# Two norms behind attention, each in an early and a late part

**Trace summary.** The page is one execution under the profiler, slowest core; times in us unless marked ns, Lnnn a source line. Parts: engine busy times, 40 slices in busy tenths (PEclk is TensorE's granted clock), DMA queues, the critical chain, the costliest instruction groups (busy, mean ns, idle before and its releaser), DMA issues. The chain is left out here.

```text
span 2789.8 us, 37305 instructions
## 1 busy us (share of the span) xinstructions
PE 2667.5 (96%) x14205; PEld 2186.5 (78%) x14209; DVE 1814.7 (65%) x3216; ACT 1078.7 (39%) x1732; POOL 897.8 (32%) x462
## 2 busy tenths in 40 slices
PE   8998998889989999999899999999999999999999
PEld 5776774333477878878788899999999988888887
DVE  7959432111141538429775099998988967889888
ACT  3225734223243322137643233334555533333333
POOL 0011122222224330121120357886322234455542
PEclk9996999999999999999999999999999999999999
DMA  8830048999633345300232147886799799999995
GB/s 349 312 119 1 1 156 325 389 412 368 255 136 121 136 175 186 131 31 1 108 105 93 61 141 249 299 295 219 246 308 322 287 361 391 377 396 391 389 409 218
DMA packets 135472, 646.34 MB, mean 232 GB/s; under 512 B 21536, under 2 KB 22432, under 8 KB 91040
## 3 DMA queue, kind: packets, MB, share of 16 engines
q1 hardware_dynamic: 86224, 485.11, 46.2%
q0 software_dynamic: 48384, 158.38, 15.1%
q10 hardware_dynamic: 720, 0.96, 0.1%
HBM read 620.25 MB, written 75.50 MB: 249 GB/s over the span
## 5 line engine op out<-in xcount | busy, mean ns | idle before, releaser
L195 PE MATMUL psum<-h_hi,w_hi 128*128 128x384 f32 (+1 forms) x1808 | 666.2, 368 | 20.4 <-DVE h_lo L575 4.4
L197 PE MATMUL psum<-h_hi,w_lo 128*128 128x384 f32 (+1 forms) x1808 | 652.5, 361 | 0.0
L196 PE MATMUL psum<-h_lo,w_hi 128*128 128x384 f32 (+1 forms) x1808 | 652.1, 361 | 0.0
L176 POOL TENSOR_TENSOR w_lo<-ring,w_hi 128x2048 fp32r<-128x2048 f32 x39 | 182.7, 4684 | 753.0 <-ACT w_hi L169 569.8
L195 PEld LDWEIGHTS psum<-h_hi,w_hi 128*128 128x128 f32 x1808 | 342.5, 189 | 56.8 <-issue 22.5
L197 PEld LDWEIGHTS psum<-h_hi,w_lo 128*128 128x128 f32 x1808 | 341.8, 189 | 33.9
L196 PEld LDWEIGHTS psum<-h_lo,w_hi 128*128 128x128 f32 x1808 | 342.7, 190 | 32.4 <-issue 1.9
L2700 ACT ACTIVATE w_hi<-ring 128x2048 fp32r<-128x2048 f32 x127 | 242.5, 1910 | 215.0 <-PE psum L197 195.9
L195 PE MATMUL psum<-w_hi,a_hi 128*128 128x512 f32 x768 | 300.4, 391 | 4.7 <-DVE w_lo L2708 3.9
L197 PE MATMUL psum<-w_hi,a_lo 128*128 128x512 f32 x768 | 299.4, 390 | 0.0
L196 PE MATMUL psum<-w_lo,a_hi 128*128 128x512 f32 x768 | 299.3, 390 | 0.0
(11 more groups left out here) (512 smaller groups left out, 4666.6 us busy)
## 6 DMA issues: line engine op xcount, KB each, us to landing
ring<-in_weights SPq DMA_DIRECT2D x199, 1024.0 KB, 7.2
w_expert_in<-in_experts_in SPq DMA_DIRECT2D x32, 2048.0 KB, 11.9
hid_dram<-hid_acts SPq DMA_DIRECT2D x64, 384.0 KB, 5.1
gates_dram<-block_gates SPq DMA_DIRECT2D x24, 1024.0 KB, 12.4
hid_tiles<-hid_dram SPq DMA_DIRECT2D x62, 384.0 KB, 7.6
gate_tiles<-gates_dram SPq DMA_DIRECT2D x15, 1536.0 KB, 13.1
o<-in_ada_later SPq DMA_DIRECT2D x16, 1024.0 KB, 6.6
w_expert_down<-in_experts_down SPq DMA_DIRECT2D x16, 1024.0 KB, 12.0
```

Source lines behind the costliest of these rows:

```text
L176: eng.tensor_tensor(lo, slot(k, n), hi.bitcast(F32), ALU.subtract).then_inc(k.w_ready, 1)
L195: k.nc.tensor.matmul(out, hi, x_hi, start=start, stop=False)
L196: k.nc.tensor.matmul(out, hi, x_lo, start=False, stop=False)
L197: return k.nc.tensor.matmul(out, lo, x_hi, start=False, stop=stop)
```

**Starting point.**

| | us |
|---|---|
| median of three runs | 2790.2 |
| lowest, highest | 2789.42, 2796.99 |
| profiled execution, device time | 2791.78 |
| its span | 2789.8 |
| TensorE busy in the span | 2667.5 (96%) |
| VectorE busy | 1814.7 (65%) |
| ScalarE busy | 1078.7 (39%) |
| GpSimd busy | 897.8 (32%) |

**Computes.**

```python
def first_block(x, c, ...):
        h = rms_norm(x, g_mix[l]) * (1.0 + scale_m) + shift_m
        x = x + gate_m * hybrid_mixer(h, w_in[l], ...)
        h = rms_norm(x, g_ffn[l]) * (1.0 + scale_f) + shift_f
        x = x + gate_f * hierarchical_moe(h, ...)
...
def hybrid_mixer(h, w_in, b_forget, g_out_a, g_out_b, w_out):
    ...
    o = jnp.concatenate([rms_norm(oa, g_out_a), rms_norm(ob, g_out_b)], axis=-1)
    return o @ w_out
...
def mix_branches(q, k_all, v_all, z, gate_logits, lam, lam_init, subln_g, ...):
    o = diff_attention(q, k_all, v_all, lam)
    o = rmsnorm(o, subln_g) * (1.0 - lam_init)
    y_attn = o.reshape(B, L, ATTN_OUT) @ w_branch_attn
    y_sgu = spatial_gating(...) @ w_branch_sgu
    g_attn, g_sgu = jnp.split(jax.nn.sigmoid(gate_logits), 2, axis=-1)
    return (g_attn * y_attn + g_sgu * y_sgu) @ w_out
```

**Modification.** The groups of each norm (the two halves of the first mixer, the eight heads of the second) are divided into an early part, whose attention is finished before the last units (the forgetting half; heads 0 to 6), and a late part (the sparse half; head 7). The early part's sums, root, scaling and transposes are put into the attention's block; the root's table load moves there with them. The late part's transposes come between two steps of the first products, at step 2 and step 5, and eight small matmuls are put ahead of the first products. In the first mixer the DMA of the triangle ("before") becomes the second of its block and needs no wait for the rows to be read. ScalarE makes the high part of a mixer's second weight tile ahead of the late chunks' high parts. In the second mixer the high parts of the next three tiles come at c = 0, 3 and 6 of the mixed branch and no longer at c = 2, 4 and 6. The tables of the norm now lie in tensors that exist anyway.

```diff
@@ -410,17 +410,19 @@
     mm.then_inc(done, 1)
-def first_products(k, pe, outs, tile, source, done, ready):
+def first_products(k, pe, outs, tile, source, done, norm, turn_late_at):
     wait_split(k, pe, tile)
     hi, lo = parts(k, tile)
-    for kc in range(KC):
-        ready(min(kc + 1, KC - 1))
+    for step, kc in enumerate(norm.order):
+        if step == turn_late_at:
+            norm.turn_late(pe)
+        norm.split(pe, max(step, 1))
         for c, out in enumerate(outs):
             at = (c * KC + kc) * P
-            mm = split_products(k, out, hi[:, at:at + P], lo[:, at:at + P], source[0][:, kc], source[1][:, kc], kc == 0, kc == KC - 1)
-            if kc == KC - 1:
+            mm = split_products(k, out, hi[:, at:at + P], lo[:, at:at + P], source[0][:, kc], source[1][:, kc], step == 0, step == KC - 1)
+            if step == KC - 1:
                 mm.then_inc(done, 1)
@@ -657,6 +659,7 @@
     per_unit = choices // first_sparse
     assert choices == per_unit * first_sparse
     DEEP = 3
+    norm = k.norm = HeadNorm(k, k.squares[:], k.head_total, k.vecs[:, G_OUT:G_OUT + KC], range(1, 2), ((3,), (2, 3)))
     def new_keys(q):
         return q < 2 or q >= index_pairs and (pairs[q - index_pairs][0] == 1 or q < index_pairs + first_sparse // TT + 2)
@@ -801,6 +804,7 @@
                         turn(t - 2)
                     if t >= DEEP:
                         weigh(t - DEEP)
+                norm.turn_early(pe)
             @block.vector
             def _(dve):
@@ -889,6 +893,13 @@
                             choose(per_unit * t + c)
                     if t > DEEP:
                         normalise(t - DEEP - 1)
+                    if t == n:
+                        dve.wait_ge(square_done, 2 * first_sparse)
+                        norm.sum_early(dve)
+                    if t == n + 1:
+                        norm.invert_early(dve)
+                        for i in norm.by_vector(norm.early_by_scalar):
+                            norm.scale_by_vector(i, norm.early)
             @block.gpsimd
             def _(pool):
@@ -973,7 +984,14 @@
                         p, i = units[t]
                         if i == 1 and p < len(pairs) - 1:
                             split(index_pairs + p + 1)
-                    if t > DEEP + 1:
+                    if t == n:
+                        norm.load_root()
+                        norm.root_early(act)
+                    if t == n + 1:
+                        square(t - DEEP - 3)
+                    if t == n + 3:
+                        norm.scale_early_by_scalar(act)
+                    if t > DEEP + 1 and t != n:
                         square(t - DEEP - 2)
     k.again = [Again(square_done, 2 * n), Again(exped, 2 * n)] + [
         Again(sem, n) for sem in (scored, maxed, turned, turned_copied, weighed)] + [Again(out_copied, n - first_sparse)]
@@ -983,69 +1001,141 @@
 class HeadNorm:
...
+    def __init__(self, k, squares, total, gain, early, by_scalar, gain_scale=1.0):
+        self.k, self.squares, self.total, self.gain, self.gain_scale = k, squares, total, gain, gain_scale
+        self.early_by_scalar, self.late_by_scalar = by_scalar
         self.turn, k.head_norms = k.head_norms, k.head_norms + 1
...
+        self.groups = squares.shape[2]
+        self.width = D // self.groups
+        per_group = KC // self.groups
+        self.early, self.late = early, range(early.stop, self.groups) if early.start == 0 else range(0, early.start)
+        self.order = [g * per_group + c for part in (self.early, self.late) for g in part for c in range(per_group)]
+        self.n_early = len(self.early) * per_group
+        self.gains, self.idle = k.head_gains, k.head_idle
+    def part(self, view, groups):
+        return view[:, :, groups.start:groups.stop]
+    def rows(self, t, groups):
+        return self.k.o[:, t, groups.start * self.width:groups.stop * self.width].rearrange("p (g n) -> p g n", g=len(groups))
+    def sum_squares(self, groups):
+        nc, total = self.k.nc, self.part(self.total, groups)
+        if self.squares.shape[-1] > 1:
+            self.k.vstep(nc.vector.tensor_reduce(total, self.part(self.squares, groups), AX.X, ALU.add))
+        nc.vector.tensor_scalar(total, total, 1.0 / self.width, EPS, ALU.mult, ALU.add).then_inc(self.k.head_norm_sems[0], 1)
+    def invert(self, dve, groups, half):
+        std_ready, rooted = self.k.head_norm_sems[0], self.k.head_norm_sems[5]
+        total = self.part(self.total, groups)
+        dve.wait_ge(rooted, 2 * self.turn + half + 1)
+        self.k.nc.vector.reciprocal(total, total).then_inc(std_ready, 1)
+        dve.wait_ge(std_ready, 4 * self.turn + 2 * half + 2)
+    def scale_by_vector(self, t, groups):
+        rows = self.rows(t, groups)
+        rstd = self.part(self.total, groups)[:, t].unsqueeze(2).broadcast_to([P, len(groups), self.width])
+        self.k.nc.vector.tensor_tensor(rows, rows, rstd, ALU.mult).then_inc(self.k.head_norm_sems[1][self.turn], 1)
+    def scale_by_scalar(self, t, groups):
+        for g in groups:
+            part = self.k.o[:, t, g * self.width:(g + 1) * self.width]
+            ins = self.k.nc.scalar.activation(part, part, ACT.Copy, scale=self.total[:, t, g:g + 1])
+        ins.then_inc(self.k.head_norm_sems[2][self.turn], 1)
+    def by_vector(self, by_scalar):
+        return [t for t in range(TT) if t not in by_scalar]
+    def sum_early(self, dve):
+        self.sum_squares(self.early)
+        self.k.vstep(self.k.nc.vector.tensor_scalar(self.gains, self.gain, self.gain_scale, None, ALU.mult))
+    def invert_early(self, dve):
+        self.invert(dve, self.early, 0)
+    def load_root(self):
+        self.k.nc.scalar.activation(self.idle, self.k.eps[:, 0:1], ACT.Sqrt)
+    def root(self, act, groups, half):
+        std_ready, rooted = self.k.head_norm_sems[0], self.k.head_norm_sems[5]
+        total = self.part(self.total, groups)
+        act.wait_ge(std_ready, 4 * self.turn + 2 * half + 1)
+        self.k.nc.scalar.activation(total, total, ACT.Sqrt).then_inc(rooted, 1)
+    def root_early(self, act):
+        self.root(act, self.early, 0)
+    def scale_early_by_scalar(self, act):
+        act.wait_ge(self.k.head_norm_sems[0], 4 * self.turn + 2)
+        for t in self.early_by_scalar:
+            self.scale_by_scalar(t, self.early)
+    def turn_rows(self, pe, chunks, by_scalar, scaled_earlier):
+        k, nc = self.k, self.k.nc
+        _std_ready, scaled, scaled_by_scalar, turned, _copied, _rooted = k.head_norm_sems
+        by_vector = self.by_vector(by_scalar)
+        order = (*by_vector, *by_scalar)
+        for t in order:
+            if t in by_vector:
+                pe.wait_ge(scaled[self.turn], scaled_earlier[0] + by_vector.index(t) + 1)
+            else:
+                pe.wait_ge(scaled_by_scalar[self.turn], scaled_earlier[1] + by_scalar.index(t) + 1)
+            for c in chunks:
+                mm = nc.tensor.transpose(k.psum[:, self.order.index(c), t * P:(t + 1) * P], k.o[:, t, c * P:(c + 1) * P], k.ident[:])
+                if t == order[-1]:
+                    mm.then_inc(turned, 1)
+    def turn_early(self, pe):
+        self.turn_rows(pe, self.order[:self.n_early], self.early_by_scalar, (0, 0))
+    def turn_late(self, pe):
+        self.turn_rows(pe, self.order[self.n_early:], self.late_by_scalar, (TT - len(self.early_by_scalar), len(self.early_by_scalar)))
+    def begin(self, split):
+        self.parts, self.high_turn, self.k.activations = split, self.k.activations, self.k.activations + 1
     def vector(self, dve):
...
+        k, nc = self.k, self.k.nc
+        def low(step):
+            c = self.order[step]
+            dve.wait_ge(k.activation_high, KC * self.high_turn + step + 1)
+            nc.vector.scalar_tensor_tensor(self.parts[1][:, c], k.psum[:, step], self.gains[:, c:c + 1], self.parts[0][:, c].bitcast(F32),
+                                           ALU.mult, ALU.subtract).then_inc(k.head_norm_sems[4], 1)
+        self.sum_squares(self.late)
+        low(0)
+        low(1)
+        self.invert(dve, self.late, 1)
+        for t in self.by_vector(self.late_by_scalar):
+            self.scale_by_vector(t, self.late)
+        for step in range(2, KC):
+            low(step)
+    def scalar(self, act, between):
+        k, nc = self.k, self.k.nc
+        def high(step):
+            c = self.order[step]
+            act.wait_ge(k.head_norm_sems[3], KC * self.turn + step + 1)
+            nc.scalar.activation(self.parts[0][:, c], k.psum[:, step], ACT.Copy, scale=self.gains[:, c:c + 1]).then_inc(k.activation_high, 1)
+        high(0)
+        high(1)
+        self.root(act, self.late, 1)
+        if self.late_by_scalar:
+            act.wait_ge(k.head_norm_sems[0], 4 * self.turn + 4)
+        for t in self.late_by_scalar:
+            self.scale_by_scalar(t, self.late)
+        for step in range(2, self.n_early):
+            high(step)
+        between()
```

(59 more changed lines are left out.)

**Effect.** Change in run time: -0.45%.

The changed kernel took 2777.59 us (median of seven runs, 2774.65 to 2780.80), against 2789.64 us before; the ratio is 0.9955, with a 95% interval of 0.9944 to 0.9965. That is 12.05 us less (about 9.8 to 15.6 by the interval). The forecast was 2782.0 us with a range down to 2778.0, so the kernel came out faster than the whole range, by 0.4 us. The profiled execution took 2775.89 us, its span was 2774.1 us.

A forecast was written before the change was run, and what follows sets the result against it. TensorE's near-idle gaps at both norms were taken as the bound. Savings of 4.2, 3.5 and 1.01 us, about 8.7, less half a microsecond, took 2789.64 us to 2782.0 us, range 2778.0 to 2787.0.

The forecast's parts named there:

- The gaps on TensorE bound the kernel there: Both norms: the path runs through TensorE, nearly idle for 12.0 and 11.2 us between last weighted values and first product.
- The work moved by the first norm: First mixer's gap before the first products: moving most norm work into attention's tail cuts 12.0 to 7.8, 4.2 us less.
- A transpose was priced at 0.16 us: Both norms' transposes on TensorE: 5.17/32 = 0.16 us each, so 16 take 2.6 us and 28 take 4.5 us.
- The clock: TensorE around the first norm: 0.52 of full speed, about 1.2 GHz; counted only as a possible loss through the first products.
- The second norm, 3.5 us: Second mixer's gap before the first products: 7.7 of 11.2 us stay, 3.5 us less.
- The wait of 1.01 us for the third weight tile: Mixed branch: TensorE's 1.01 us wait for the third tile's low part goes, its split starting once its buffer is free.
- The order of the splits, 1 us: Mixed branch: the third tile's split starts as soon as its buffer is free, saving a TensorE wait of 1.01 us.
- The half microsecond taken off for the table load and late parts: Both mixers: half a microsecond subtracted from the gain for the earlier table load and waits at the late parts.
- The barrier, estimated at 0.35 us: Gap at each norm: a barrier that stays there, estimated at 0.35 us.
- The sum: Whole kernel: gains of about 8.7 us, less half a microsecond, giving 2782.0 us.
- The earlier load of the triangle: First mixer: needed only so that the shortened first products do not wait for the triangle; no gain of its own.
- The way to the other side: Both sets of 48 first products at low clock, each about 11 us longer, near 2804 us; slower by over 0.3%: 0.07.

**Why the prediction was wrong.**

**The main cause of the outcome.** TensorE stood nearly idle between each attention and the products behind it. The change takes most of the norm's work out of these gaps, and with early transposes and dummies (small matmuls whose results nobody uses) it keeps TensorE's clock up in what is left of them and behind them. The first mixer became 7.11 us shorter (56.05 to 48.94 us between the same two instructions) and the second 3.55 us, 10.7 of the 12.05 us measured. With the first mixer's norm put back whole, without its dummies, the kernel took 2787.41 us, a ratio to before of 0.9981 instead of 0.9955, and the first mixer 56.02 us again. The forecast was 8.2 us faster.

**The gaps on TensorE bound the kernel there: right.** From the last weighted values to the first product there were 12.0 us at the first norm and 11.2 at the second; 4.4 and 6.0 are left.

**The work moved by the first norm, forecast at 4.2 us: right in kind, mis-sized by its transposes.** The gap lost 7.6 us, and the products with the late transposes among them took 1.8 us more (13.04 instead of 11.28 us up to the router's first matmul), so the work gave 5.8 us. About 2.1 of these are clock too: the 32 transposes took 5.89 us before, and 3.83 at close to full clock behind ten dummies. A transpose was priced at 0.16 us, from a row of the second norm over which the clock was at a mean of 0.76; at full clock it took 0.12 us (16 in 1.92 us). With the eight dummies left out the first mixer was 4.04 us shorter than before, close to the 4.2; that is luck in part, as the work still gave 5.8 us there, and a lower clock at the first products took 1.5 us of it back.

**The clock: the step that failed.** The sum held no term for what the clock would give back; the forecast spoke of the clock only as a way to lose, and did not price the dummies. The kernel before ran near the lower level of 1.2 GHz at the first norm (0.52 from 350 to 355 us) and again from 374 to 378 us, at a granted 0.57, where 14 matmuls ran in place of 21, about 1.6 us. The price of a transpose, from a row at 0.76, carried the lower clock into the changed kernel as well. With the change the clock is 1.00 in both places. Leaving the dummies out kept the gap at 4.4 us, but brought a stretch at 0.57 to the first products and one behind them; it cost 3.07 us in the first mixer and 1.36 us in the second. That kernel took 2783.24 us, a ratio of 0.9965, which is near 2780 us beside a kernel before of 2789.64 us and inside the range; its interval meets that of the whole change, so it is the trace that tells them apart. Dummies alone, without moved work, did not do it: with 24 of them ahead of the old transposes (7.2 us of matmuls) the ratio was 1.0002, and with ten the first mixer gained 0.66 us. The Trainium skill, in "TensorE: Matmul & The Clock Gate", section "What's actually happening", says that the array is throttled by default and that activity lifts the throttle; the traces agree at the first norm, with 1.00 where dummies filled the wait and 0.57 behind an idle 2.69 us.

**The second norm, 3.5 us: undersized.** The gap lost 5.1 us and the late transposes gave back 0.5, so 4.6 us. The error is the price of a transpose again: 28 took 3.51 us, where 0.16 us each makes 4.5.

**The wait of 1.01 us for the third weight tile: gone as forecast, but paid back later.** A wait of 2.34 us came at the output matrix's first tile. The first products now end before x (the last of three loads that VectorE's first step waits for together) has landed, so that VectorE begins the mixed branch at 1383.45 us, 7 us after its work before, and 16.0 us after the first product where it was 10.6. One of its subtractions then takes 4.40 us instead of 0.69 beside a split on GpSimd; the kernel before has such a hold too (4.37 us), so what is new is the late begin. ScalarE, behind VectorE's steps in its order, makes the high part of the output matrix's first tile only at 1407.45 us. With x on a wait of its own VectorE began 4.5 us earlier and the wait fell to 1.10 us. The Trainium skill, in "SBUF — State Buffer", section "SBUF: two separate sides", says that VectorE with two inputs in SBUF and a GpSimd operation that reads SBUF lock each other out for a whole instruction; this trace agrees, 4.40 us beside a GpSimd split of 4.79.

**The order of the splits, 1 us: misjudged in kind.** It was counted as a wait of 1 us saved. With the old order back behind the new norms TensorE waited 6.04 us at the third tile and the second mixer took 91.81 us, longer than the 89.49 before any change. It is what lets the second norm's gain through.

**The half microsecond taken off for the table load and late parts: about half of it came.** The root's table load held up the last copy of probabilities, and the last weighted values of the first mixer took 3.53 us instead of 3.27. For the late parts TensorE waited nowhere as long as 0.2 us. The barrier, estimated at 0.35 us, left TensorE idle for 0.44.

**The sum.** In the first mixer the trace has 5.8 us of work, 1.6 us of clock behind the products and 0.3 us lost to the table load: 7.1 us. In the second it has 4.6 us of work and 1.0 us of a wait that went, less 2.3 us of the new wait: 3.3 of the 3.55 us. So the terms for the work were 2.7 us short and the clock's 1.6 us was left out, and the new wait of 2.3 us, which the sum did not have either, hid more than half of that. The 0.4 us between the measured time and the range is small beside the interval; the errors in the terms are not.

**The earlier load of the triangle (a constant of the router's stage): rightly given no gain of its own, as far as is shown.** With ten dummies and the old load, products that ended a little earlier waited 0.58 us for it. No run took this part alone out of the change.

**The way to the other side, low clock through both sets of first products (2804 us): did not occur.** Its mechanism did in part when the dummies were left out, for some 3 to 4 us at a time.

**What stays open.** The stretches between the mixers and ahead of them vary by several microseconds from one profile to the next, also where nothing is changed in them; the difference between 10.7 us in the mixers and 12.05 us in the medians lies within the interval, and no run assigns it. The times by stage are of one profiled execution of each kernel. And a wait alone does not tell whether the clock falls: a wait of 2.34 us at the output matrix's first tile was followed by 1.00 in the whole change, and one of 2.36 us at the same place by 0.57 with the first norm put back.

**What to carry to other kernels.**

Price a gap on TensorE twice: the work that leaves it, and what the clock does in the gap and behind it (here 3.07 us in one mixer hung on eight small matmuls). A row of transposes or matmuls next to an idle stretch is a price at a mixed clock; divide it only after reading the granted clock of its window. When a gap closes, look for the load or the split that the gap used to hide, for it is the next to be waited for, and a reordering that looks worth 1 us alone may be what carries the gain.

**What was not expected of the hardware.**

- At the first norm the lower clock came in pairs in four kernels: once in the gap and once more 17 to 24 us later, right behind the router's short matmuls (350 and 374 us before; 355 and 372 us without dummies; also with the first norm put back and with ten dummies). With 24 dummies the first stretch came without the second. At the second norm, where the clock fell before and without dummies too, no second stretch followed. Why it returns no run here shows.
- Sixteen dummy matmuls (2.02 us, from eight calls) in a wait of 2.7 us, which delay nothing, were worth 3.07 us in the first mixer; twenty put ahead of the old transposes ran 3.98 us, at a clock already low (0.62 in that window), and left the first mixer only 0.66 us shorter. One difference that shows is that the sixteen met the engine while its clock was still at 1.00; the two kernels differ in the moved work as well.
